# An encoder block on eight cores: values projected untransposed, a new projection order, the position transform ahead of attention, and a softmax sum shared with GpSimd

### What is the reference?

```python
h = rmsnorm(x, g_mix)
z = h @ w_in                  # [q 1536 | k 1536 | v 1536 | f 512 | gate_a 2048 | gate_f 2048]
q, k = partial_rope(q), partial_rope(k)          # 6 heads, 2 maps each, 128 wide
for each head:                                   # all 4096 keys, no mask
    p = softmax(q_c @ k_c.T / sqrt(128))         # c = 0, 1: the two maps
    o = (p[0] - lam * p[1]) @ v                  # v 256 wide
o = rmsnorm(o, g_subln) * (1 - lambda_init)
F = real(fft2(f over positions and 128 channels of each of 4 groups))
x = x + (sigmoid(gate_a) * (o @ w_attn_branch) + sigmoid(gate_f) * (F @ w_four_branch)) @ w_out
x = x + (silu(h2 @ w_gate) * (h2 @ w_up)) @ w_down           # h2 = rmsnorm(x, g_ffn)
return rmsnorm(x, g_final)
```

### Which lines change?

The values of a piece are projected as positions by columns, by 128 plain matmuls for 512 columns and 1024 positions (3 such entries for each piece), with weights laid out for it, and stored so that attention reads them by a plain DMA. Pieces are formed at other times: piece 0 is kept whole on chip while its squares are summed, piece 1 is formed beside the first units of piece 0, and the squares of 2 and 3 are taken beside the gate units; all squares go through TensorE with ones in bf16 (128 matmuls of 512 columns instead of 16 in f32), and all seven sums are VectorE's. x is laid out by pieces. Products rotate through six PSUM banks instead of eight. ScalarE's queue issues the stores. The position transform and its channel step run at the start of the attention stage from tables loaded beforehand, and its result and the normalised attention output stay on chip for the channel stage. In attention the first of the two additions for four items, and the squaring of the output, are GpSimd's; the eight slots wait on the first addition alone, and scores are issued one item earlier. The channel stage waits for single signals, and five of its weight tiles are loaded during attention.

```diff
 def projection_plan():
+    pair = [(2 * i, 2 * i + 1) for i in range(12)] + [(2 * i, 2 * i + 1) for i in range(18, 34)]
+    qk, gate, keys = pair[:12], pair[12:], pair[6:12]
+    def alone(P, ms):
+        order.append(('f', P, None))
+        order.extend(('u', P, m) for m in ms)
+    def values(P):
+        order.extend(('v', P, b) for b in range(3))
+    alone(0, qk[:10])
+    w1 = (1, len(order))
+    alone(1, qk[:10])
+    begins = len(order)
+    for m in qk[10:] + gate:
+        order.extend([('u', 0, m), ('u', 1, m)])
+    ws = (begins, len(order))
+    values(1)
+    begin2 = len(order)
+    values(0)
+    w2 = (begin2, len(order))
+    order.append(('f', 2, None))
+    values(2)
+    order.extend(('u', 2, m) for m in keys)
+    w3 = (w2[1], len(order))
+    alone(3, keys[:3])
+    values(3)
+    order.extend(('u', 3, m) for m in keys[3:])
...
+    first = [(0, s) for s in range(17)]
+    for x in range(24):
+        first.append((0, 17 + x))
+        if x < 16:
+            first.append((1, x))
+    for (lo, hi), steps in ((w1, [(1, s) for s in range(16, 41)]),
+                            (ws, [(3, s) for s in range(17)] + [(2, s) for s in range(17)]),
+                            (w2, [(2, s) for s in range(17, 41)]),
+                            (w3, [(3, s) for s in range(17, 41)])):
...
 def projection_stage(g):
     def pe(e, w):
...
+                for j in range(2):
+                    ins = e.matmul(pb[6 + j][:], lhsT=onesb[:], rhs=sqb[s % 2][:, j * 512:(j + 1) * 512], start=s == 0, stop=s == 15, skip_group_check=True)
...
+            if u['kind'] == 'v':
+                for t in range(8):
...
+                    for k in range(16):
+                        c = (0 if k < 8 else 4) if t < 4 else (3 if k < 8 else 1)
...
+                        ins = e.matmul(pb[use % 6][:], lhsT=H[:, c, k % 8, sl], rhs=rhs, start=k == 0, stop=k == 15)
...
     def dve(e, w):
...
                     e.tensor_tensor(out=H[:, 2, k, :], in0=B11, in1=B22, op=ALU.add).then_inc(*formed.mark(P, k, 2))
+                    e.tensor_tensor(out=H[:, 6, k, :], in0=B21, in1=B22, op=ALU.add).then_inc(*formed.mark(P, k, 6))
+                    e.tensor_tensor(out=H[:, 5, k, :], in0=B11, in1=B12, op=ALU.add).then_inc(*formed.mark(P, k, 5))
...
 def attention_stage(g):
     def pe(e, w):
-        for s in g.stage_a_done:
+        for s in (g.a_evicted, g.a_summed, g.a_logs):
             w.wait_ge(*s.end())
...
+        for u in range(8):
+            position(u)
+            if u > 0:
+                channel(u - 1)
+        channel(7)
+        w.wait_ge(*folded.end())
         score(0)
         score(1)
...
-        for i, (si, c, kc) in enumerate(items):
-            h, qb = steps[si]
-            if i + 2 < n_items:
-                score(i + 2)
+        for x in range(n_items + 1):
+            if x + 2 < n_items:
+                score(x + 2)
+            if x == 0:
+                continue
+            i = x - 1
...
-            if kc % 4 == 1 and waiting is not None:
-                ones_product(*waiting)
-                waiting = None
+            if c == 1 and si > 0 and kc == 7:
+                sum_squares(e, w, si - 1)
+            late = c == 1 and si > 0
+            if waiting and (kc in (1, 13, 14, 15, 17, 21, 25, 29) if late else kc % 4 == 1):
+                ones_product(*waiting.pop(0))
...
     def act(e, w):
...
                 w.wait_ge(*valued.when(i - 8))
-                w.wait_ge(*group.when(pi, pc, pk // 4 * 4 + 3))
+                w.wait_ge(*paired.when(pi, pc, pk // 4 * 4 + 3))
             e.activation(out=pT[:, i % 8, :], in_=psc[i % 3][:], func=AF.Exp, scale=scale).then_inc(*exped.mark(i))
...
     def dve(e, w):
-                e.tensor_tensor(out=gs2[gp][:], in0=pT[:, b:b + 2, :], in1=pT[:, b + 2:b + 4, :], op=ALU.add).then_inc(*group.mark(si, c, kc, 'half'))
...
+                w.wait_ge(*paired.when(si, c, kc))
+                if i >= 16:
+                    w.wait_ge(*ones_mm.when(*items[i - 16]))
+                e.tensor_tensor(out=gs1[kc // 4 % 4][:], in0=gs2[gp][:, 0, :], in1=gs2[gp][:, 1, :], op=ALU.add).then_inc(*group.mark(si, c, kc))
...
     def pool(e, w):
-        pass
+        w.wait_ge(*chan.end())
+        def square(si):
...
+            for j in range(2):
+                ins = e.tensor_tensor(out=sq[:, j, :], in0=oo[:, j, :], in1=oo[:, j, :], op=ALU.mult)
+            ins.then_inc(*sqd.mark(si))
+        for i, (si, c, kc) in enumerate(items):
+            if kc % 4 != 3:
+                continue
+            b = i % 8 - 3
+            w.wait_ge(*exped.when(i))
+            if i >= 11:
+                w.wait_ge(*group.when(*items[i - 8]))
+            e.tensor_tensor(out=gs2[kc // 4 % 2][:], in0=pT[:, b:b + 2, :], in1=pT[:, b + 2:b + 4, :], op=ALU.add).then_inc(*paired.mark(si, c, kc))
+            if si > 0 and c == 0 and kc == 19:
+                square(si - 1)
...
     def sp(e, w):
-                e.dma_start_transpose(out=vh[b][:, c0:c0 + 8, :], in_=g.vT_scr[2 * h:2 * h + 2, :, c0 * 128:(c0 + 8) * 128].rearrange("a p n -> (a p) n")).then_inc(*v_in[b].mark(h))
+                e.dma_start(out=vh[b][:, c0:c0 + 8, :], in_=g.v_scr[h, :, c0:c0 + 8, :]).then_inc(*v_in[b].mark(h))
...
-def fourier_stage(g):
...
 def channel_stage(g):
...
-                w.wait_ge(*on_in[tb].end())
...
+                if dc == 0:
+                    if tb == 2:
+                        g.last_sum_squares(e, w)
+                        w.wait_ge(*g.c_scaled.when(23, 0))
+                    w.wait_ge(*g.c_normed.when(20 + tb))
...
-        for tb in range(4):
-            e.dma_start(out=on_all[:, tb, :, :], in_=g.oT_scr[tb]).then_inc(*on_in[tb].mark('o'))
-            e.dma_start(out=y_all[:, tb, :, :], in_=g.yT_scr[tb]).then_inc(*on_in[tb].mark('y'))
```

More of the change, by code:

```diff
@@ L27 @@
 K1 = 1024
+CST = 212832 - 1024 - 8 * K1
 BASE = 16512
@@ L86, in take @@
         return self.nc.alloc_sbuf_tensor_at(self.tag + name, shape, dt, offset=BASE + off)
-NSEG = 5
+FORM_STEPS = 41
 def projection_plan():
[L97 to L113, removed]
+    pair = [(2 * i, 2 * i + 1) for i in range(12)] + [(2 * i, 2 * i + 1) for i in range(18, 34)]
+    qk, gate, keys = pair[:12], pair[12:], pair[6:12]
+    order = []
+    def alone(P, ms):
[21 more added lines that the diff above has]
+    order.extend(('u', 3, m) for m in keys[3:])
@@ L114, in projection_plan @@
     n = len(order)
     units = [i for i in range(n) if order[i][0] == 'u']
+    at_slot = {}
+    first = [(0, s) for s in range(17)]
[7 more added lines that the diff above has]
+                            (w3, [(3, s) for s in range(17, 41)])):
+        slots = [(i, s) for i in range(lo, hi) for s in range({'u': 4, 'v': 8, 'f': 0}[order[i][0]])]
+        for x, step in enumerate(steps):
+            at_slot.setdefault(slots[x * len(slots) // len(steps)], []).append(step)
@@ L127, in bank @@
         return len(uses) - 1
[L129 to L140, removed]
     loaded = False
     for i, (kd, P, m) in enumerate(order):
-        e = {'kind': kd, 'P': P, 'm': m, 'i': i, 'pre': [], 'slots': [[], [], [], []]}
-        if i == 0:
-            e['pre'] = first
+        e = {'kind': kd, 'P': P, 'm': m, 'i': i, 'pre': first if i == 0 else []}
+        e['slots'] = [at_slot.get((i, s), []) for s in range(8)]
         if kd == 'f':
@@ L151, in projection_plan @@
             nout += 2
-            e['slots'][3] = take(2)
-            e['issue'] = 4
+            loaded = False
+        elif kd == 'v':
+            e['w'] = list(range(len(loads), len(loads) + 4))
+            loads += [('v', (m, q), i) for q in range(4)]
+            e['comb'] = ncomb
+            ncomb += 4
+            e['combined_here'] = order[i - 1][0] != 'v'
+            e['next_v'] = i + 1 if order[i + 1][0] == 'v' else None
+            e['bank'] = [bank(('v', i, t)) for t in range(8)]
+            e['out'] = list(range(nout, nout + 4))
+            nout += 4
+            last_m = None
             loaded = False
         else:
[L156 to L166, removed]
+            e['fresh'] = m != last_m
+            if e['fresh']:
                 e['w'] = [len(loads), len(loads) + 1]
@@ L180, in projection_plan @@
             nxt = bool(nu) and order[nu[0]][2] != m
-            loaded = nxt and not any(order[q][0] == 'f' for q in range(i, nu[0]))
+            loaded = nxt and nu[0] == i + 1
             e['next_comb'] = ncomb if loaded else None
             e['next_w'] = [len(loads), len(loads) + 1] if loaded else None
-            e['bank'] = {b: bank(('u', i, b)) for b in (1, 2, 3, 4)}
+            e['bank'] = {b: bank(('u', i, b)) for b in (3, 4, 1, 2)}
             e['out'] = [nout, nout + 1]
@@ L224, in projection_stage, with last_product @@
     xs = x_loads()
+    x_at = {key: n for n, key in enumerate(xs)}
+    by_entry = {e['i']: e for e in entries}
+    def last_product(P):
+        u = by_entry[last_use[P]]
+        return product.when(u['i'], 6 if u['kind'] == 'u' else 7)
```

(157 more changed lines are left out.)

645 lines of the change are left out of this document (326 added, 319 removed).

### What did one profiled run look like?

One profiled execution on the slowest core, in us unless ns is written; L12 is line 12 of the kernel. 1 busy time (PEld: TensorE's weight loads), 2 busy tenths in 40 slices (PEclk: granted clock), 3 DMA queues, 4 the chain that ended last, 5 costly groups with the idle time before them and its releaser, 6 DMA issues.

```text
span 5131.1 us, 65790 instructions; the slowest of 8 cores (5105.1 to 5131.1 us)
## 1 busy us (share of the span) xinstructions
PE 4530.1 (88%) x20560; PEld 2014.1 (39%) x20560; DVE 2620.9 (51%) x4076; ACT 1595.8 (31%) x2632; POOL 477.9 (9%) x596
## 2 busy tenths in 40 slices
PE   1687999956796999999996599979999999999997
PEld 0233444422342444444442244434444444444443
DVE  4765444576653444444443155466665226777312
ACT  1211222222124888888885100111111001111000
POOL 4410000044100000000000000000000000000000
PEclk9898999988898999999998899989999999999999
DMA  7754333477554022022002445975554666676454
GB/s 188 184 128 103 87 85 91 105 206 187 120 117 85 11 46 44 12 44 44 13 11 66 139 120 141 232 181 90 85 89 87 161 155 131 131 134 112 86 108 129
DMA packets 277376, 550.12 MB, mean 107 GB/s; under 512 B 74544, under 2 KB 127792, under 8 KB 274992
## 3 DMA queue, kind: packets, MB, share of 16 engines
q0 software_dynamic: 67392, 241.20, 28.7%
q1 hardware_dynamic: 209648, 304.71, 19.6%
HBM read 673.74 MB, written 100.66 MB: 151 GB/s over the span
## 4 chain that ended last, share of the span: by engine, by line
PE 78%; DVE 7%; DMA 6%; issue 3%; ACT 3%; SPq 2%; POOL 1%; ACTq 0%; DVEq 0%; POOLq 0%
PE pb L1284 21%; PE pb L334 17%; PE pb L798 12%; PE pb L1306 12%; PE pb L769 6%; PE pb L1247 3%; PE pb L1260 3%; PE pb L776 2%; DMA b_x<-xT 1%; ACT c_p L845 1%; DMA e_x<-xT 1%; PE pb L352 1%; PE pb L1252 1%; PE pb L1026 1%; DMA b_rp<-rope_s 1%
## 5 line engine op out<-in xcount | busy, mean ns | idle before, releaser
L798 PE MATMUL pb<-c_p,c_v 128*128 128x512 bf16 x3072 | 914.5, 379 | 50.1 <-ACT c_p L845 50.0
L845 ACT ACTIVATE c_p<-pb 128x512 bf16<-128x512 f32 x1536 | 891.4, 596 | 215.6 <-PE pb L769 173.6
L334 PE MATMUL pb<-b_h,b_c 128*128 128x512 bf16 x3680 | 830.6, 385 | 86.5 <-ACT b_tx L416 84.2
L1284 PE MATMUL pb<-e_h,e_c 128*128 128x512 bf16 x3520 | 774.1, 379 | 0.0
L769 PE MATMUL pb<-c_q,c_k 128*128 128x512 bf16 x1536 | 583.0, 380 | 59.4 <-DMA c_q<-q_scr 37.7
L1306 PE MATMUL pb<-e_a,e_w 128*128 128x512 bf16 x2816 | 608.1, 379 | 0.0
L334 PEld LDWEIGHTS pb<-b_h,b_c 128*128 128x128 bf16 x3680 | 363.3, 99 | 542.3 <-issue 124.4
L921 DVE TENSOR_TENSOR c_gs<-c_p 128x1024 bf16<-128x1024 bf16 x384 | 265.7, 692 | 508.0 <-ACT c_p L845 504.9
L1284 PEld LDWEIGHTS pb<-e_h,e_c 128*128 128x128 bf16 x3520 | 344.4, 98 | 415.6 <-issue 0.5
L334 PE MATMUL pb<-b_h,b_w 128*128 128x512 bf16 x1472 | 352.5, 390 | 168.9 <-DVE b_h L470 158.4
L798 PEld LDWEIGHTS pb<-c_p,c_v 128*128 128x128 bf16 x3072 | 292.8, 98 | 434.1 <-issue 111.6
(11 more groups left out here) (135 smaller groups left out, 4001.7 us busy)
## 6 DMA issues: line engine op xcount, KB each, us to landing
e_w<-w_gu POOLq DMA_DIRECT2D x176, 512.0 KB, 7.6
b_w<-w_z POOLq DMA_DIRECT2D x132, 512.0 KB, 7.8
b_x<-xT SPq DMA_DIRECT2D x128, 512.0 KB, 5.7
e_w<-w_dn POOLq DMA_DIRECT2D x64, 512.0 KB, 7.4
e_w<-w_o POOLq DMA_DIRECT2D x32, 512.0 KB, 7.6
e_x<-xT SPq DMA_DIRECT2D x64, 256.0 KB, 7.7
x_scr<-e_x SPq DMA_DIRECT2D x64, 256.0 KB, 7.1
e_hx<-x_scr SPq DMA_DIRECT2D x64, 256.0 KB, 5.7
```

The lines of the kernel that those rows point to most:

```text
L334: ins = e.matmul(pb[use % 8][:], lhsT=lhs(k), rhs=hop[P % 2][:, c, k, :], start=first and k == 0, stop=k == 7, skip_group_check=True)
L798: ins = e.matmul(pacc[c][j][:], lhsT=vh[h % 2][:, kc, j * 128:(j + 1) * 128], rhs=pT[:, i % 8, :], start=kc == 0, stop=kc == 31)
L845: e.activation(out=pT[:, i % 8, :], in_=psc[i % 3][:], func=AF.Exp, scale=scale).then_inc(*exped.mark(i))
L1284: ins = e.matmul(bank((hf, ff, b))[:], lhsT=lhs[:, k, :], rhs=h_ops[:, c, k, :], start=first and k == 0, stop=k == 7, skip_group_check=True)
```

### What were the times without the change?

| what | value |
|---|---|
| time, median of 3 runs | 5139.03 us (5135.98 to 5139.41) |
| the profiled execution | 5132.71 us, span 5131.1 us on the slowest core (5105.1 to 5131.1) |
| TensorE (PE) busy | 4530.1 us, 88% of the span, 20560 matmuls |
| VectorE (DVE) busy | 2620.9 us, 51% |
| ScalarE (ACT) busy | 1595.8 us, 31% |
| GpSimd (POOL) busy | 477.9 us, 9% |
| TensorE's longest waits | 158.4 us for L470 (forming), 84.2 us for L416, 83.7 us for L594 (sum of squares) |
| chain that ended last | PE 78%, DVE 7%, DMA 6%, issue 3%, ACT 3% |

### What was predicted before the run?

The prediction took TensorE to bound the kernel, at 0.216 us a matmul in full stretches. Gains of 183 (projection), 37 and 92 (around attention) sum to 312 us, giving about 4827; it predicted 4830 us, between 4755 and 4920.

### Did it help?

The kernel now needs 2.0% more time.

The changed kernel is slower: 5237.07 and 5243.93 us against 5135.98 to 5144.64 us, a ratio of 1.0196 (95% interval 1.0171 to 1.0221).

The account below looks back on a forecast made before the run.

Parts of the forecast that it names:

- Attention neither gains nor loses: Inside attention: no gain and no loss expected, plus or minus 60 us, with four items at about 3.05 us.
- the forecast's bad case: In attention: GpSimd and VectorE slow each other, four items take 4 us, costing 365 us, ending at 5190; slower 0.02.
- VectorE's half would come late for the ones matmul: In attention: GpSimd's addition fits only narrowly, so VectorE's addition comes late; no gain or loss expected, plus or minus 60 us.
- GpSimd's pace fits: In attention: GpSimd's addition of 1024 columns (2.41 us before), with two squarings a step, fits narrowly in about 3.05 us.
- The projection gains 183 us: In the projection: losses fall from 393 to 145 us, 248 less; 304 more matmuls cost 65; net gain 183.
- the time lost beyond the opening: In the projection: 20 us lost elsewhere, besides about 100 at the start and some 25 beside piece 0.
- The opening loses 100 us and VectorE 25 beside the first piece: In the projection: one exposed forming at the start, about 100 us, and some 25 where VectorE is slower beside piece 0.
- The transform ahead of attention, and results kept on chip, gain 129 us: Around attention: 37 us gained by covering the first head's loading, 92 between the last rescaling and the channel stage's first product.

### Why the prediction of a gain was wrong

Forecast were 4830 us, a gain of 309; measured was a loss of about 100. The main cause of the loss is the division of the softmax sum between GpSimd and VectorE. With that sum alone put back on VectorE and all else of the change kept, the kernel took 5000 to 5034 us, 2.5% less than before the change; with it, 5237 to 5244, 2% more. The mechanism is shown by the same instruction with and without company: VectorE's second addition took 0.42 us while GpSimd was idle and 2.22 us where one of GpSimd's additions ran beside it, ending 0.3 us after that one. Of its 384 executions 91 were stretched so, and 175 of the 180 us that TensorE's ones matmul waited for the sum lay behind these. A final scaling of two SBUF operands went from 746 to 1640 ns in the mean and back to 745 when GpSimd's addition was taken away; a rescaling with one operand in PSUM stayed at 676 to 686 throughout. The ones matmul stood two items behind the last exponential of its four; with it two items later the wait was 65 us and the kernel 5101 to 5126.

The Trainium skill, SBUF — State Buffer, section "Who interferes with whom", says that a VectorE instruction with two SBUF inputs contends with a GpSimd instruction that reads SBUF, and that one with at most one SBUF input, outside the 2-port modes, does not. Its section "Summary: rules for kernel authors" says that the second one to issue blocks until the first finishes. This trace agrees on all three, with the numbers above; in all 91 cases VectorE's was the second.

Step by step:

- *Attention neither gains nor loses.* Wrong, and by 173 us (1180 to 1352 us from first to last score, or 3.52 us for four items in the mean, where 3.05 was expected and 4 was the forecast's bad case). The forecast saw that VectorE's half would come late for the ones matmul, and put the cost of that at nothing because GpSimd's pace fits. The pace did fit (2.15 us in 2.8 us). What mattered was the latency of a chain of two engines up to the matmul that wants its result, and that chain grew by up to a whole GpSimd operation wherever the next of these had begun before VectorE's addition did. The forecast also missed the other side: without the division attention fell to 1114 us, a gain of 66 that the other moves there brought.
- *The projection gains 183 us.* Wrong: it ended at 1631 us, not 1563, so it lost 68. The term that was mis-sized is the time lost beyond the opening, put at 20 us. It was about 260: the stage's 5728 matmuls are 1237 us at 0.216 us, it ended at 1631, and 134 of the 394 us lost lie in the first 410 us. Two waits of the new order made 192 of it. Each value entry could start to load two of its four weight tiles only when the entry before had ended, and TensorE stood about 9 us per entry; with the tiles loaded in another order and released earlier, nothing else changed, the kernel took 5119 to 5139 us, 113 less. And the matmuls over squares stood in TensorE's queue where ScalarE had not yet squared; two places later the gate units no longer waited for them and the kernel took 5154 to 5180 us, 79 less. Both could be read from the changed kernel's code: what a slot's reload waits for, and which engine's work lies in front of the operand. With both put right some 60 us beyond the opening remain lost; their cause was not separated.
- *The opening loses 100 us and VectorE 25 beside the first piece.* About right: the 92 matmuls of the first 100 us and the 581 of the next 160 are worth 20 and 125 us at 0.216, so 115 were lost by 260 us, and 19 in the 150 us behind.
- *The transform ahead of attention, and results kept on chip, gain 129 us.* Right: from the projection's end to the first score it was 37 us before and is 65 after with the transform in it; from the last score to the channel stage's first product 158 before and 4 after. That is 126.

What a wait costs was no step of the forecast, but the runs show it. Taking the three causes away one at a time brought 229, 113 and 79 us, where TensorE's waits that went with them were 180, 80 and 57. In a stretch behind a stop of 2.79 us TensorE's granted clock was 0.50 (1.2 GHz) and matmuls started 0.427 us apart, not 0.216. In the stretch of the values the clock was 0.85, a mixture of the 2.4 GHz level and the 1.2 GHz one, against 0.97 with most of the waits gone.

With the three put right at once the kernel took 4802 to 4810 us, where 4827 had been forecast for the change as it was. That the two are so near is in part luck: the projection then ended at 1431 us, which is 132 gained and not 183, and attention gained 66 that the forecast did not have; the transform and the results kept on chip gained 126 again. What the sum left out were the three waits that the change brought in.

### What carries over to other kernels?

Before work goes to an engine that is idle, follow the result to its reader: count how long the chain over both engines is when their operations meet, not only whether the idle engine keeps the pace, and give the reader that much lead. Here two items of lead gave back 129 us, and leaving the sum on one engine 229. For every new order of loads ask which product frees the slot that the next load needs; here, to load first the tiles that are read only early, and to release them then, gave back 113 us. In a queue that runs in order, a small matmul on another engine's fresh result belongs a few places behind, not beside, the work that makes it.

### What did the runs show of the hardware?

VectorE's addition of 512 columns in bf16, both operands in SBUF, took 0.42 us alone and 2.2 us where it began just after one of GpSimd's 2.12 us additions; in all 91 stretched cases it ended 0.28 to 0.29 us after GpSimd's operation. Its rescaling with an operand in PSUM took the same time beside GpSimd (679 to 684 ns, 46 times) as without it (673 to 691, 50 times). GpSimd's addition of 1024 columns took 2.15 us in bf16 after the change and 2.41 us in f32 before it, in another stage and beside other work, little gain from elements of half the size. Short waits cost TensorE more than their length: 0.257 us a matmul over 545 us of gate units with 54 us of waits in them, and 0.218 with these gone.
